# Three of 31 convolution taps moved from TensorE to ScalarE and VectorE

**Profiler page.** How to read it: one execution, slowest core, us unless ns; L and a number is a source line. 1 busy time by engine, 2 the same in 40 slices (tenths; PEclk the granted TensorE clock), 3 DMA queues, 4 the chain that set the end, 5 groups by cost and what they waited for, 6 DMA issues and landing times.

```text
span 2210.6 us, 42499 instructions; the slowest of 8 cores (2200.9 to 2210.6 us)
## 1 busy us (share of the span) xinstructions
PE 2098.7 (95%) x14052; PEld 965.5 (44%) x14052; DVE 1510.6 (68%) x2371; ACT 1017.1 (46%) x1871; POOL 910.7 (41%) x1271
## 2 busy tenths in 40 slices
PE   6599999999889999999999999999989999999994
PEld 2244444444444444444444444444444444444442
DVE  2476666786667666778666677766675667787666
ACT  1344445554445444445534455544453444555442
POOL 1235444553523454445334334434440443444344
PEclk9799999999999999999999999999999999999997
DMA  9865465455636655655988443544236344435431
GB/s 150 176 155 128 120 136 136 124 134 140 126 80 155 155 114 127 139 126 143 191 168 184 117 123 106 131 117 132 77 112 122 99 116 120 121 110 136 117 95 62
DMA packets 209447, 283.07 MB, mean 128 GB/s; under 512 B 94224, under 2 KB 162192, under 8 KB 205392
## 3 DMA queue, kind: packets, MB, share of 16 engines
q1 hardware_dynamic: 191920, 229.24, 40.1%
q0 software_dynamic: 17312, 51.12, 14.2%
HBM read 140.20 MB, written 85.54 MB: 102 GB/s over the span
## 4 chain that ended last, share of the span: by engine, by line
PE 88%; SPq 4%; DMA 3%; DVE 2%; issue 1%; POOL 1%; ACT 0%; DVEq 0%; POOLq 0%; ACTq 0%
PE pb L329 47%; PE pb L420 18%; PE pb L362 11%; PE pb L341 10%; SPq L991 3%; DMA w_gb<-wb 1%; DMA Sb<-a2T 1%; PE pb L404 1%; SPq L981 1%; PE pb L371 1%; DVE xres L646 0%; DVE yT L640 0%; DVE xres L660 0%; POOL yT L892 0%; POOL psc L852 0%
## 5 line engine op out<-in xcount | busy, mean ns | idle before, releaser
L420 PE MATMUL pb<-w_o,yT 128*128 128x512 bf16 x2080 | 461.5, 383 | 15.8 <-POOL yT L892 11.8
L660 DVE SCALAR_TENSOR_TENSOR xres<-xres,pb 128x512 f32<-128x512 f32 (+1 forms) x260 | 173.2, 684 | 354.1 <-PE pb L420 354.1
L476 ACT ACTIVATE nt_a<-xres 128x512 bf16<-128x512 f32 (+1 forms) x260 | 162.7, 626 | 366.2 <-DVE xres L660 365.9
L420 PEld LDWEIGHTS pb<-w_o,yT 128*128 128x128 bf16 x2080 | 205.2, 99 | 266.1 <-issue 26.1
L885 POOL TENSOR_TENSOR tT<-tT,tmpa 128x512 f32<-128x512 f32 x128 | 182.0, 1450 | 321.8 <-ACT tmpa L559 321.7
L850 POOL TENSOR_TENSOR psc<-pst 128x2 f32<-128x2 f32 x130 | 85.3, 657 | 537.7 <-ACT nt_a L476 537.5
L362 PE MATMUL pb<-Sb,Wst 128*32 128x512 bf16 (+1 forms) x4352 | 239.2, 379 | 36.4 <-DMA Sb<-a2T 36.4
L329 PE MATMUL pb<-xT,w_bg 128*128 128x512 bf16 (+1 forms) x1088 | 234.5, 375 | 19.7 <-DMA w_bg<-wb 19.7
L497 ACT ACTIVATE sgb<-pb 128x512 f32<-128x512 f32 x128 | 76.4, 597 | 362.6 <-PE pb L329 362.6
L329 PE MATMUL pb<-xT,w_bv 128*128 128x512 bf16 (+1 forms) x1088 | 230.8, 370 | 8.8 <-DVE csq L770 7.6
L329 PE MATMUL pb<-xT,w_ga 128*128 128x512 bf16 (+1 forms) x1088 | 228.8, 368 | 3.6 <-ACT vn L537 3.6
(11 more groups left out here) (102 smaller groups left out, 2573.1 us busy)
## 6 DMA issues: line engine op xcount, KB each, us to landing
Sb<-a2T SPq DMA_DIRECT2D x512, 135.0 KB, 3.8
xres<-xp SPq DMA_DIRECT2D x64, 512.0 KB, 7.9
x1f<-xres SPq DMA_DIRECT2D x64, 512.0 KB, 2.8
xres<-x1f SPq DMA_DIRECT2D x64, 512.0 KB, 6.4
yp<-xres SPq DMA_DIRECT2D x64, 512.0 KB, 2.7
x1b<-xres POOLq DMA_DIRECT2D x64, 256.0 KB, 4.8
xT<-xpT POOLq DMA_DIRECT2D x15, 1024.0 KB, 10.1
w_o<-wb POOLq DMA_DIRECT2D x4, 1024.0 KB, 22.1
```

The source lines that it names most:

```text
L420: ins = e.matmul(bank(key)[:un.pt, :], lhsT=yT[:, k, 128 * j:128 * j + un.pt], rhs=W["o0" if n2 == 0 else "o1"][:, k, :], start=(k == 0), ...
L476: e.activation(out=junk[:PT, n2, :], in_=xres[j][:PT, 512 * n2:512 * n2 + 512], func=AF.Square, accum_out=pst[:PT, j, 1, n2:n2 + 1]).then_ ...
L660: e.scalar_tensor_tensor(out=xres[j][:PT, 512 * n2:512 * n2 + 512], in0=xres[j][:PT, 512 * n2:512 * n2 + 512], scalar=ALPHA, in1=bank(key) ...
```

**Old kernel.**

| | before |
|---|---|
| median time | 2213.77 us (lowest 2213.07) |
| profiled execution, its own time | 2212.16 us |
| profiled execution, span of the slowest core | 2210.6 us |
| spans of the eight cores | 2200.9 to 2210.6 us |
| granted TensorE clock, mean of a core | 0.978 to 0.980 of full |
| TensorE busy (matmul) | 2098.7 us, 95% |
| VectorE busy | 1510.6 us, 68% |
| ScalarE busy | 1017.1 us, 46% |
| GpSimd busy | 910.7 us, 41% |
| chain that ended last | 88% TensorE, 4% SyncE's DMA queue, 3% DMA, 2% VectorE |

**Reference program.**

```python
def layer(x, conv_hist, ...):
    h = einsum('bsd,de->bse', x, w_in)
    u, v, ga, bv, bg, gb = split(h)                 # 512 columns each
    u = gelu(u)
    v = layer_norm(gelu(v), a_ln_g, a_ln_b)
    y_a = u * spatial_gating(v, a_ws, a_bias) * silu(ga)
    a = bv * sigmoid(bg)
    c = depthwise_causal_conv(conv_hist, a, b_conv_w, b_conv_b)   # 31 taps
    y_b = silu(layer_norm(c, b_ln_g, b_ln_b)) * silu(gb)
    y = concat([y_a, y_b]) @ w_out
    return layer_norm(ALPHA * x + y, post_ln_g, post_ln_b)
```

**Change tried.** Tap 28 is done by ScalarE (scale by the tap's weight, plus the bias, into `cT`), taps 29 and 30 by VectorE (multiply and add into `cT`), both straight from `a2T`. TensorE does taps 0 to 27 in seven steps. VectorE, and not ScalarE, empties the convolution's banks: `dve_conv` adds the bank to `cT`. ScalarE squares `cT` instead of the bank. Two of the four additions stand ahead of the normalisation of the output's third row block, two behind it. The history copy on GpSimd also waits for the taps.

```diff
+PTAPS = 28
+NMM = PTAPS // 4
...
-                pb.add((n, "conv", m), "A")
+                pb.add((n, "conv", m), "D")
...
-                for mm in range(8):
+                for mm in range(NMM):
...
-        def act_conv(e, un):
+        def act_tap(e, un):
...
+            for m in range(4):
+                e.wait_ge(s_ev["D"], pb.empty((n, "bv", m)))
+                w = un.segs[0][1]
+                e.activation(out=cT[:, m, 0:T].rearrange("p (s c) -> p s c", c=w), in_=a2v[:, m, :, PTAPS:PTAPS + w],
+                             func=AF.Identity, bias=cbc(l, m), scale=tapw(l, PTAPS, m)).then_inc(s_ta, 1)
+
+        def act_csq(e, un):
...
-                e.activation(out=cT[:, m, 0:T], in_=bank(key)[:, 0:T], func=AF.Identity, bias=cbc(l, m), scale=1.0)
-                e.activation(out=csq[:, m, 0:T], in_=bank(key)[:, 0:T], func=AF.Square, bias=cbc(l, m),
-                             scale=1.0).then_inc(s_ev["A"], 1)
+            for m in range(4):
+                e.wait_ge(s_ev["D"], pb.empty((n, "conv", m)))
+                e.activation(out=csq[:, m, 0:T], in_=cT[:, m, 0:T], func=AF.Square).then_inc(s_csq, 1)
...
             act_bg(e, un)
+            if not un.sample:
+                act_tap(e, un)
             act_gb(e, un)
...
                 act_out(e, units[n - 1])
-                act_conv(e, un)
+                act_csq(e, un)
                 act_v(e, un)
...
+        def dve_tap(e, un):
...
+            for i in range(2):
+                k = PTAPS + 1 + i
+                for m in range(4):
...
+                    e.scalar_tensor_tensor(out=c, in0=a2v[:, m, :, k:k + w], scalar=tapw(l, k, m), in1=c, op0=ALU.mult,
+                                           op1=ALU.add).then_inc(s_tp, 1)
+
+        def dve_conv(e, un, ms):
+            n, T = un.n, un.T
+            for m in ms:
+                key = (n, "conv", m)
+                e.wait_ge(s_grp, pb.full(key))
+                e.wait_ge(s_tp, 8 * n + 4 + m + 1)
+                e.tensor_tensor(out=cT[:, m, 0:T], in0=bank(key)[:, 0:T], in1=cT[:, m, 0:T], op=ALU.add).then_inc(s_ev["D"], 1)
...
         def dve_out(e, un, nxt=None):
...
+                if nxt is not None and j == nj - 1:
+                    dve_conv(e, nxt, [0, 1])
                 if j:
                     dve_norm(e, un, j - 1)
             if nxt is not None:
+                dve_conv(e, nxt, [2, 3])
                 dve_csum(e, nxt)
-            dve_norm(e, un, un.nj - 1)
+            dve_norm(e, un, nj - 1)
...
         def dve_csum(e, un):
...
-            e.wait_ge(s_ev["A"], pb.empty((n, "conv", 1)))
+            e.wait_ge(s_ev["D"], pb.empty((n, "conv", 1)))
             e.tensor_tensor(out=acc, in0=c(0), in1=c(1), op=ALU.add).then_inc(s_cadd, 1)
+            e.wait_ge(s_csq, 4 * n + 2)
             e.tensor_tensor(out=q(0), in0=q(0), in1=q(1), op=ALU.add).then_inc(s_cadd, 1)
...
                 dve_bv(e, un)
+                if not un.sample:
+                    dve_tap(e, un)
```

More of the change, by code:

```diff
@@ L82, in build_nc @@
     a_bias = dr("a_bias", [DEPTH, 2, 4, 128])
-    convw = dr("convw", [128, DEPTH, 16, 8])
-    chvec = dr("chvec", [128, DEPTH, 4, 4])
+    convw = dr("convw", [128, DEPTH, 16, NMM])
+    chvec = dr("chvec", [128, DEPTH, 4 + CONV_K - PTAPS, 4])
     post_ln_g = dr("post_ln_g", [DEPTH, D])
@@ L133, in ring_sample @@
             for m in range(cnt):
-                pb.add((n, kind, m), "D" if kind == "sgu" else "A")
+                pb.add((n, kind, m), "D")
         pb.add((n, "mean", 0), "A")
@@ L219, in build_nc @@
         s_cadd = sem("cadd")
+        s_tw = sem("tw")
+        s_ta = sem("ta")
+        s_tp = sem("tp")
+        s_csq = sem("csq")
         s_cn = sem("cn")
@@ L256, in build_nc @@
         sm4 = sb("sm4", [128, 4])
-        Wst = sb("Wst", [128, 16, 8, 32], BF16)
-        wTt = sb("wTt", [128, DEPTH, 16, 8])
+        Wst = sb("Wst", [128, 16, NMM, 32], BF16)
+        wTt = sb("wTt", [128, DEPTH, 16, NMM])
         WmT = [sb(f"WmT{l}", [128, 8, 128], BF16) for l in range(DEPTH)]
@@ L263, in build_nc @@
         pbb = sb("pbb", [128, D])
-        cvec = sb("cvec", [128, DEPTH, 4, 4])
+        cvec = sb("cvec", [128, DEPTH, 4 + CONV_K - PTAPS, 4])
         trilb = sb("trilb", [128, 128], BF16)
@@ L269, in build_nc @@
             (lambda l, m: cvec[:, l, 2, m:m + 1]), (lambda l, m: cvec[:, l, 3, m:m + 1])
+        tapw = lambda l, k, m: cvec[:, l, 4 + k - PTAPS, m:m + 1]
         tril_f = mean_sb[:, 0:128]
@@ L361, in pe_conv @@
                             rhs = Sv[:, 4 * m + g, 4 * mm:4 * mm + un.T]
-                        ins = e.matmul(out, lhsT=Wst[:, 4 * m + g, mm, :], rhs=rhs, start=(mm == 0), stop=(mm == 7),
+                        ins = e.matmul(out, lhsT=Wst[:, 4 * m + g, mm, :], rhs=rhs, start=(mm == 0), stop=(mm == NMM - 1),
                                        tile_position=(0, 32 * g))
@@ L497, in act_gb @@
                 e.activation(out=b_gb(un, m), in_=bank(key)[:, 0:T], func=AF.Silu).then_inc(s_ev["A"], 1)
-        def act_conv(e, un):
+        def act_tap(e, un):
             n, l, T = un.n, un.layer, un.T
+            a2v, Sv = views(un)
+            if n:
+                e.wait_ge(s_yb, 4 * n)
+            else:
+                e.wait_ge(s_tw, 1)
+            for m in range(4):
[5 more added lines that the diff above has]
+            n, T = un.n, un.T
             if n:
                 e.wait_ge(s_ya, 4 * n)
-                e.wait_ge(s_yb, 4 * n)
-            else:
-                e.wait_ge(s_vec, 16)
             for m in range(4):
-                key = (n, "conv", m)
-                e.wait_ge(s_grp, pb.full(key))
-                e.activation(out=cT[:, m, 0:T], in_=bank(key)[:, 0:T], func=AF.Identity, bias=cbc(l, m), scale=1.0)
-                e.activation(out=csq[:, m, 0:T], in_=bank(key)[:, 0:T], func=AF.Square, bias=cbc(l, m),
-                             scale=1.0).then_inc(s_ev["A"], 1)
+                e.wait_ge(s_ev["D"], pb.empty((n, "conv", m)))
+                e.activation(out=csq[:, m, 0:T], in_=cT[:, m, 0:T], func=AF.Square).then_inc(s_csq, 1)
         def act_mean(e, un):
@@ L603, in dve_wst @@
                 out=Wst[:].rearrange("p g m c -> p (g m) c"),
-                in0=wTt[:, l].rearrange("p g m -> p (g m)").unsqueeze(2).broadcast_to([128, 128, 32]), scalar=0.5,
-                in1=i32m[:].unsqueeze(1).broadcast_to([128, 128, 32]), op0=ALU.mult, op1=ALU.mult).then_inc(s_wst, 1)
+                in0=wTt[:, l].rearrange("p g m -> p (g m)").unsqueeze(2).broadcast_to([128, 16 * NMM, 32]), scalar=0.5,
+                in1=i32m[:].unsqueeze(1).broadcast_to([128, 16 * NMM, 32]), op0=ALU.mult, op1=ALU.mult).then_inc(s_wst, 1)
         def dve_prologue(e):
@@ L613, in dve_prologue @@
             dve_wst(e, 0)
+            e.wait_ge(s_vec, 16)
+            e.tensor_scalar(out=cvec[:, :, 4:, :], in0=cvec[:, :, 4:, :], scalar1=0.5, scalar2=None, op0=ALU.mult).then_inc(s_tw, 1)
             e.wait_ge(s_tril, 16)
@@ L650, in dve_norm @@
                                    op0=ALU.mult, op1=ALU.add).then_inc(s_xo, 1)
+        def dve_tap(e, un):
+            n, l, T = un.n, un.layer, un.T
+            a2v, Sv = views(un)
+            w = un.segs[0][1]
+            if n == 0:
+                e.wait_ge(s_tw, 1)
+            for i in range(2):
+                k = PTAPS + 1 + i
+                for m in range(4):
+                    if i == 0:
+                        e.wait_ge(s_ta, 4 * n + m + 1)
+                    else:
+                        e.wait_ge(s_tp, 8 * n + m + 1)
+                    c = cT[:, m, 0:T].rearrange("p (s c) -> p s c", c=w)
+                    e.scalar_tensor_tensor(out=c, in0=a2v[:, m, :, k:k + w], scalar=tapw(l, k, m), in1=c, op0=ALU.mult,
+                                           op1=ALU.add).then_inc(s_tp, 1)
+        def dve_conv(e, un, ms):
+            n, T = un.n, un.T
+            for m in ms:
[3 more added lines that the diff above has]
+                e.tensor_tensor(out=cT[:, m, 0:T], in0=bank(key)[:, 0:T], in1=cT[:, m, 0:T], op=ALU.add).then_inc(s_ev["D"], 1)
         def dve_out(e, un, nxt=None):
-            n, PT = un.n, un.pt
-            for j in range(un.nj):
+            n, PT, nj = un.n, un.pt, un.nj
+            for j in range(nj):
                 for n2 in range(2):
@@ L703, in dve_csum @@
             a0 = 6 * n
-            e.wait_ge(s_ev["A"], pb.empty((n, "conv", 1)))
+            e.wait_ge(s_ev["D"], pb.empty((n, "conv", 1)))
             e.tensor_tensor(out=acc, in0=c(0), in1=c(1), op=ALU.add).then_inc(s_cadd, 1)
+            e.wait_ge(s_csq, 4 * n + 2)
             e.tensor_tensor(out=q(0), in0=q(0), in1=q(1), op=ALU.add).then_inc(s_cadd, 1)
-            e.wait_ge(s_ev["A"], pb.empty((n, "conv", 2)))
+            e.wait_ge(s_ev["D"], pb.empty((n, "conv", 3)))
             e.wait_ge(s_cadd, a0 + 2)
             e.tensor_tensor(out=acc, in0=acc, in1=c(2), op=ALU.add).then_inc(s_cadd, 1)
+            e.wait_ge(s_csq, 4 * n + 3)
```

(14 more changed lines are left out.)

**After the run.** New time over old: 1.0185, so slower.

| | before | after |
|---|---|---|
| median time | 2213.77 us | 2267.31 us (lowest 2247.42) |
| ratio after / before, 95% interval | | 1.0185 [1.0133, 1.0238] |
| profiled execution, its own time | 2212.16 us | 2267.31 us |
| profiled execution, span of the slowest core | 2210.6 us | 2265.4 us |
| span of core 5 | 2209.3 us | 2242.1 us |

The kernel became slower, by 1.3 to 2.4%. The median after is of five executions, two of them in a slow state in which half of the cores had a lower clock (2455.69 and 2486.95 us), while the ratio compares the other three alone, which took 2247.42, 2249.42 and 2267.31 us.

A forecast was written before the change was run, and what follows sets the result against it. TensorE, busy 95% of the span, was taken to bound the kernel; its 0.89 us gain per tile is more than eaten by a loop through VectorE, +24 us less a little, giving 2232 us, between 2198 and 2257.

The forecast's parts named there:

- The gain on TensorE: Convolution on TensorE: one of eight accumulation steps removed, saving 0.89 us per tile, 29.9 us in all.
- The taps for nothing: VectorE ahead of the output blocks: eight tap passes, 5.5 us per tile, fit into 7.92 us idle at no cost.
- The delay of 1.9 us: VectorE between last output block and channel sums: four additions, less the 0.76 us wait for GpSimd, delay the sums 1.9 us.
- The slack of 1.1 us: Between ScalarE's first ga eviction and TensorE's next bg block: about 1.1 us spare, so bg starts 0.8 us later than before.
- The sum of +24 us: TensorE's later bg start, 0.8 us per tile over some 30 tiles: +24 us, less a little where tiles have more slack.
- The strongest doubt: Additions and squares wait on each other: delay 3 us, 1.9 us lost per tile, about 2270 us; slower by over 2%: 0.11.

**Why the prediction was right, and what it missed.**

The main cause: the four additions of the convolution's bank into `cT` lie on VectorE's queue between its last output block and the channel sums, delay the sums by 1.83 us in each tile, and so delay the ga evictions, whose bank the next tile's bg block needs. A round of TensorE grew from 63.93 to 64.79 us (64.91 in the second layer) although its own work shrank. With ScalarE emptying the convolution again and the four additions gone, all taps still computed, the round was 63.07 us and the time 0.9928 of that before; with VectorE's taps alone left out it stayed at 64.80 us and 1.0148.

- The gain on TensorE, predicted as 0.89 us per tile: right. The convolution of a tile took 6.23 us instead of 7.09, and the run without the additions realised it, 63.93 - 63.07 = 0.86 us per round.
- The taps for nothing in VectorE's idle time ahead of the output blocks: right for the full tiles, wrong for the two sample units. There the taps stand directly ahead of the output blocks and wait for ScalarE's tap. VectorE in the second sample unit on core 5 after, with the output product's start:

```profile
1654.82 15.41 PE L427 MATMUL pb<-w_o,yT 128*128 128x512 bf16 x64 [2.19 <-DVE yT L659]
...
1660.27 2.04 DVE L685 SCALAR_TENSOR_TENSOR cT<-a2T,cvec,cT 128x64 f32<-128x64 bf16 x8 [3.34 <-ACT cT L516]
1662.23 0.68 DVE L704 SCALAR_TENSOR_TENSOR xres<-xres,pb 128x512 f32<-128x512 f32 x1
```

  The first output block is taken up 7.4 us after the product's start; before the change it was 3.75 us (core 5):

```profile
1631.07 16.27 PE L420 MATMUL pb<-w_o,yT 128*128 128x512 bf16 x64 [1.59 <-DVE yT L640]
...
1634.82 0.69 DVE L660 SCALAR_TENSOR_TENSOR xres<-xres,pb 128x512 f32<-128x512 f32 x1 [1.65 <-PE pb L420]
```

  The sample units together took 5.9 us more on this core. That they cost nothing was the wrong step of the sum. With VectorE's taps left out the block was again taken up 3.75 us after the product's start, and a sample unit took 36.8 us on the mean of the cores, against 38.4 with all taps and 35.5 before (both from another chip): VectorE's taps are about half of this loss. Without the additions, all taps kept, it took 38.1 us. What the other half comes from was not isolated.
- The delay of 1.9 us, with two additions partly filling VectorE's wait for GpSimd: measured 1.83 us. The sum took 0.66 us an addition; with the 0.68 us that it read from the trace it gives 1.96 us.
- The slack of 1.1 us ahead of the bg block, hence 0.8 us per round: measured 0.87 us in one tile, 0.86 in the first layer, 0.98 in the second.
- The sum of +24 us over some 30 tiles: on core 5 the 25 ordinary rounds (all but the first two, those of and right after the sample units, and two in which weights are exchanged) cost 1621.97 - 1598.32 = 23.7 us, the sample units 5.9, the weight exchange 2.2, the rest 1.0, together 32.8 us. That 24 met 23.7 is in part luck: fewer rounds lost, and each lost more (0.95 us on average instead of 0.8). The forecast of 2232 us took some 6 us off the 24 for tiles with more slack, and that did not come. These 6, the sample units, the weight exchange and the rest are what it was low by on this core, 14.6 us; the lower clock granted to some cores in the profiled execution comes on top. The ratio of 1.0185 puts the time at 2213.77 x 1.0185 = 2255 us, near the upper end of the range of 2198 to 2257.

The strongest doubt, that additions and squares would wait for each other, did not come true on VectorE: in one tile read from the trace the second addition waited 0.19 us for TensorE, and the sums show no wait.

That it is the order on VectorE, and not the amount of its work, was shown by issuing only VectorE's 0.15 us shift for v's normalisation earlier, ahead of the Newton rounds of the convolution's reciprocal root: the changed kernel, nothing left out, then took 0.9983 of the time before, with rounds of 63.13 us, while the same shift in the kernel before changed nothing (1.0002).

**What to carry to other kernels.**

Work moved off the bounding engine has to fit twice: into the other engine's idle time, and into the slack of the loop that returns to the bounding engine. Here VectorE was busy for 68%, and twelve passes were added; the eight in the gap cost nothing in a full tile, the four between the output blocks and the channel sums cost more (1.7 us a round) than the matmuls saved (0.86 us). Before adding to an in-order queue, find what the bounding engine next waits for behind it, and issue a small instruction that another engine waits for ahead of long ones that it does not wait for. Then look again: here that brought the time back to 0.9983 of that before, not to the 0.9928 without the additions, in the main because each sample unit grew from some 38 to 43 us.

**What the runs showed of the hardware.**

VectorE's passes with two inputs in SBUF stretched from 0.69 to between 1.56 and 1.75 us while GpSimd ran products on SBUF operands (the kernel with the early shift, second sample unit, core 7). Each of the four stretched passes ended 0.55 us after the GpSimd product that was running when it began. The gating passes, which take one input from PSUM, did not stretch: on core 5 after, all 128 full ones took 0.74 to 0.75 us, these four under GpSimd's products:

```profile
293.70 5.80 POOL L939 TENSOR_TENSOR tT<-tT,tmpa 128x512 f32<-128x512 f32 x4 [10.34 <-ACT tmpa L573]
294.13 2.72 DVE L819 SCALAR_TENSOR_TENSOR csq<-pb,cvec,Bt 128x512 f32<-128x512 f32 x4
```

The Trainium skill, "SBUF — State Buffer", section "Who interferes with whom", says that a VectorE instruction with two SBUF inputs contends with a GpSimd instruction that reads SBUF, and its section "Summary: rules for kernel authors" that the second one to issue is blocked until the first finishes; this trace agrees, by the 0.55 us above.

ScalarE's change from the vn pass to ga cost 1.28 us for the table, 292.96 - 291.53 = 1.43 us from the end of vn to the first ga pass, and lies on the loop in the full tile shown. The Trainium skill, "ScalarE: Activation LUTs", section "What ACT_TABLE_LOAD costs", gives about 1283 ns for the load and another 1380 ns for a drain; the load agrees, a drain of that length is not seen here, and the measurement decides.
